# A mixture-of-experts kernel: ten places for weight blocks, experts written out on TensorE, the second matrix in halves

## What was changed

There is a tenth place (9) at the head of one large tensor. Its room comes from the descriptor scratch of the GpSimd queue, set to 2048, and from small tensors that move into others. The places are given out in turn: matrix 3e+i of a layer goes to place (3e+i) mod 10 of a list (HOMES). So the second matrix of expert e takes the place of the first of e-3, the third that of the second, and the first of expert e+1 that of the third of e-3. Gate and up need not be neighbours, and whichever has the lower address is loaded first. The second matrix is loaded in two halves of 1 MiB, each with a semaphore of its own, and TensorE's product of gate and up waits and signals in halves too. The 16 experts of each layer are written out on TensorE. The first matrix of expert 3 of layer 0 is loaded during the mixer.

```diff
-NSLOT = 9
+NSLOT = 10
 RING = 6
 LATE0 = 3200
-SETS = [[(4, 5, 0), (6, 7, 8), (1, 2, 3)], [(6, 7, 8), (0, 1, 2), (3, 4, 5)]]
+HOMES = [[4, 5, 0, 6, 7, 8, 1, 2, 3, 9], [6, 7, 8, 1, 5, 0, 3, 9, 4, 2]]
 
 
 def load_plan():
@@ -90,17 +90,17 @@
     plan += [(("ada", 6 + i), s) for i, s in enumerate((1, 2, 3, 4))]
     plan += [(("ada", 12), 1), ((0, 1, 0), 6), (("ada", 13), 2), (("ada", 10), 5), (("ada", 11), 0), ((0, 1, 1), 7),
              (("ada", 14), 3), ((0, 0, 0), 4), ((0, 0, 1), 5), ((0, 1, 2), 8), ((0, 0, 2), 0)]
-    plan += [((0, e, i), SETS[0][e % 3][i]) for e in range(2, EXPERTS) for i in range(3)]
-    plan += [(("ada", 15), 1), (("ada", 16), 2), (("ada", 17), 3), (("out1", 0), 4), (("out1", 1), 5), (("ada", 18), 0),
-             (("ada", 19), 1), (("ada", 20), 2), (("ada", 21), 3), ((1, 0, 0), 6), ((1, 0, 1), 7), (("ada", 22), 4),
-             (("ada", 23), 5), ((1, 1, 0), 0), ((1, 1, 1), 1), ((1, 1, 2), 2), ((1, 0, 2), 8)]
-    plan += [((1, e, i), SETS[1][e % 3][i]) for e in range(2, EXPERTS) for i in range(3)]
+    plan += [((0, e, i), HOMES[0][(3 * e + i) % NSLOT]) for e in range(2, EXPERTS) for i in range(3)]
+    plan += [(("ada", 15), 3), (("ada", 16), 9), (("ada", 17), 4), (("out1", 0), 5), (("out1", 1), 0), (("ada", 18), 1),
+             (("ada", 19), 2), (("ada", 20), 3), (("ada", 21), 9), ((1, 0, 0), 6), ((1, 0, 1), 7), (("ada", 22), 4),
+             ((1, 1, 0), 1), ((1, 1, 1), 5), (("ada", 23), 2), ((1, 1, 2), 0), ((1, 2, 0), 3), ((1, 2, 1), 9),
+             ((1, 0, 2), 8), ((1, 2, 2), 4)]
+    plan += [((1, e, i), HOMES[1][(3 * e + i) % NSLOT]) for e in range(3, EXPERTS) for i in range(3)]
...
-        ring = sb("ring", [P, RING, 4096])
+        BIG = 9152 + 128 + 3 * KD * T
+        arena = sb("arena", [P, 4096 * (RING + 1) + BIG])
+        spare = arena[:, 0:4096]
+        ring = arena[:, 4096:4096 * (RING + 1)].rearrange("p (s n) -> p s n", s=RING)
...
+        lgt = con[0:20, K_MASK + D:K_MASK + D + TT * P]
...
+        big = arena[:, 4096 * (RING + 1):]
...
-        unit_in = [sem(f"slot_filled{i}") for i in range(NSLOT)]
-        gu_in, down_in = ([sem(f"{n}_in{j}") for j in range(3)] for n in ("gate_up", "down"))
+        unit_in = {i: sem(f"slot_filled{i}") for i in range(NSLOT) if not RING <= i < NSLOT - 1}
+        first_in, down_in = ([sem(f"{n}_in{j}") for j in range(4)] for n in ("first_matrix", "down"))
+        second_in, second_in2 = ([sem(f"{n}_in{j}") for j in range(3)] for n in ("second_matrix", "second_matrix_rest"))
...
+        def at(s):
+
+            return 4096 * (s + 1) if s < RING else 4096 * (RING + 1) + LATE0 + 4096 * (s - RING) if s < NSLOT - 1 else 0
+
+        def gate_first(l, e):
+
+            return at(SLOT[(l, e, 0)]) < at(SLOT[(l, e, 1)])
+
+        def gate_and_up(l, e):
+
+            a, b = sorted(at(SLOT[(l, e, i)]) for i in range(2))
+            whole = arena[:, :]
+            return bass.AP(whole.tensor, whole.offset + a, [whole.ap[0], (b - a, 2), (1, 4096)])
+
+        def expert_fills(l, e, n):
+
+            per_layer = len(range(e % n, EXPERTS, n))
+            return 16 * (l * per_layer + e // n + 1)
...
             def fill_expert(l, e, i):
 
-                name = (l, e, i)
-                sp.dma_start(slot(name, KD if i < 2 else KF), expert_unit(l, i, e))\
-                    .then_inc((gu_in if i < 2 else down_in)[e % 3], 16)
+                if i == 0:
+                    sp.dma_start(slot((l, e, i), KD), expert_unit(l, i, e)).then_inc(first_in[e % 4], 16)
+                elif i == 1:
+                    for half in range(2):
+                        fill_half(l, e, half)
+                else:
+                    sp.dma_start(slot((l, e, i), KF), expert_unit(l, i, e)).then_inc(down_in[e % 4], 16)
+
+            def fill_half(l, e, half):
+
+                ks = slice(KD // 2 * half, KD // 2 * (half + 1))
+                sp.dma_start(slot((l, e, 1), KD)[:, ks, :], expert_unit(l, 1, e)[:, ks, :])\
+                    .then_inc((second_in, second_in2)[half][e % 3], 16)
+
+            def through(l, e):
+
+                return sp.value_load(tab[l][0:1, e + 1:e + 2], min_val=1, max_val=MAXCH)
 
             def fill_rest(l):
 
                 sp.wait_ge(M[l]["table_ready"], l + 1)
                 for e in range(3, EXPERTS):
-                    chunks = sp.value_load(tab[l][0:1, e - 2:e - 1], min_val=1, max_val=MAXCH)
-                    for i in range(3):
-                        sp.wait_ge(M[l]["gu_done" if i < 2 else "down_done"], chunks)
-                        fill_expert(l, e, i)
+                    chunks = through(l, e - 3)
+                    for half in range(2):
+                        sp.wait_ge(M[l][("gu_half", "gu_done")[half]], chunks)
+                        fill_half(l, e, half)
+                    fill_expert(l, e, 2)
+                    sp.wait_ge(M[l]["down_done"], chunks)
+                    if e < EXPERTS - 1:
+                        fill_expert(l, e + 1, 0)
...
+                if name == ("out0", 1):
+                    fill_expert(0, 3, 0)
...
+            fill(("ada", 15))
+            chunks13 = through(0, 13)
+            sp.wait_ge(M[0]["gu_done"], chunks13)
+            fill(("ada", 16))
+            fill(("ada", 17))
+            sp.wait_ge(M[0]["down_done"], chunks13)
+            fill(("out1", 0))
+            sp.wait_ge(M[0]["gu_done"], through(0, 14))
+            fill(("out1", 1))
+            chunks15 = through(0, 15)
             sp.wait_ge(M[0]["gu_done"], chunks15)
-            for i in range(2):
-                fill(("out1", i))
+            fill(("ada", 18))
             sp.wait_ge(M[0]["down_done"], chunks15)
-            fill(("ada", 18))
-            for i in range(19, 22):
+            fill(("ada", 19))
...
-            unit_free(sp, (1, 2, 0))
-            fill_expert(1, 2, 0)
+            for i in range(2):
+                unit_free(sp, (1, 2, i))
+                fill_expert(1, 2, i)
             sp.wait_ge(E("tm_tr"), 4 * TT)
             fill_expert(1, 0, 2)
-            for i in range(1, 3):
-                unit_free(sp, (1, 2, i))
-                fill_expert(1, 2, i)
+            unit_free(sp, (1, 2, 2))
+            fill_expert(1, 2, 2)
+            unit_free(sp, (1, 3, 0))
+            fill_expert(1, 3, 0)
...
-                def expert(j, lo, hi, both_filled, filled):
-
-                    s = SETS[l][j]
-                    wgu, wd = (ring, late)[s[0] >= RING][:, s[0] % RING:s[0] % RING + 2], slot((l, j, 2), KF)
+                def expert(e, lo, hi):
+
+                    wgu, wd = gate_and_up(l, e), slot((l, e, 2), KF)
                     with pe.Fori(lo, hi) as g:
                         g1, g2 = pe.snap(g + 1), pe.snap(g + 2)
                         pe.wait_ge(m["chunk_ready"], g1)
-                        pe.wait_ge(gu_in[j], both_filled)
-                        gate_up(wgu, range(KD)).then_inc(m["gu_done"], 1)
+                        pe.wait_ge(first_in[e % 4], expert_fills(l, e, 4))
+                        pe.wait_ge(second_in[e % 3], expert_fills(l, e, 3))
+                        gate_up(wgu, range(KD // 2)).then_inc(m["gu_half"], 1)
+                        pe.wait_ge(second_in2[e % 3], expert_fills(l, e, 3))
+                        gate_up(wgu, range(KD // 2, KD)).then_inc(m["gu_done"], 1)
                         rows_ready(g1)
                         gather(g2)
                         scatter()
                         sample_sums().then_inc(m["scattered"], 1)
                         pe.wait_ge(m["hid_turned"], g1)
-                        pe.wait_ge(down_in[j], filled)
+                        pe.wait_ge(down_in[e % 4], expert_fills(l, e, 4))
                         down(wd)
 
-                def bounds_of(group, n):
-
-                    word = pe.value_load(bounds[l][0:1, group], min_val=0, max_val=2 ** 24 - 1)
-                    return [pe.snap(((word >> (6 * i)) & 63).with_bounds(min_val=0, max_val=MAXCH)) for i in range(n + 1)]
-
-                with pe.Fori(0, EXPERTS // 3) as ep:
-                    both_filled, filled = ([pe.snap(n * (ep + SET_FILLS[l][j])) for j in range(2)] for n in (32, 16))
-                    b = bounds_of(bass.ds(ep, 1), 3)
-                    for j in range(3):
-                        expert(j, b[j], b[j + 1], both_filled[min(j, 1)], filled[min(j, 1)])
-                lo, hi = bounds_of(slice(5, 6), 1)
-                expert(0, lo, hi, *[n * (SET_FILLS[l][0] + EXPERTS // 3) for n in (32, 16)])
+                for e0 in range(0, EXPERTS, 3):
+                    n = min(3, EXPERTS - e0)
+                    word = pe.value_load(bounds[l][0:1, e0 // 3:e0 // 3 + 1], min_val=0, max_val=2 ** 24 - 1)
+                    b = [pe.snap(((word >> (6 * i)) & 63).with_bounds(min_val=0, max_val=MAXCH)) for i in range(n + 1)]
+                    for j in range(n):
+                        expert(e0 + j, b[j], b[j + 1])
...
-    nc = bacc.Bacc("TRN2", target_bir_lowering=False, num_devices=1)
```

(52 more changed lines are left out.)

## The computation

```python
def hier_moe(h, w_coarse, b_coarse, w_fine, b_fine, w_gate, w_up, w_down):
    ...
    for g in range(MOE_GROUPS):
        hid = jax.nn.silu(jnp.einsum('td,edf->tef', t, w_gate[g])) * jnp.einsum('td,edf->tef', t, w_up[g])
        out = out + jnp.einsum('tef,efd->td', hid * comb[:, g, :, None], w_down[g])
    return out.reshape(B, L, D)
...
def trunk(x, c, s_gla, s_conv, s_pool, start_pos, p):
    for layer in range(DEPTH):
        ...
        shift, scale, gate = ada_mod(c, p['w_ada'][layer, 0], p['b_ada'][layer, 0])
        ...
        x = layer_norm(ALPHA * x + (1 + gate) * m, ...)
        ...
        m = hier_moe(h, ...)
        x = layer_norm(ALPHA * x + (1 + gate) * m, ...)
```

## Baseline

| what | before |
|---|---|
| time, median of 3 | 816.46 us (815.68 to 821.22) |
| the profiled execution | 816.55 us, span 814.7 us |
| TensorE busy | 712.5 us (87%) |
| mean granted clock of TensorE | 0.953 |
| moved by DMA | 281.54 MB, mean 346 GB/s |
| in the chain that ended last | PE 61%, DMA 25%, DVE 6% |
| products of gate and up (L740) | 3136 matmuls: 49 chunks of 64 |

### Its profile

The page is one execution under the profiler, slowest core; times in us unless marked ns, Lnnn a source line. Parts: engine busy times, 40 slices in busy tenths (PEclk is TensorE's granted clock), DMA queues, the critical chain, the costliest instruction groups (busy, mean ns, idle before and its releaser), DMA issues.

```text
span 814.7 us, 22075 instructions
## 1 busy us (share of the span) xinstructions
PE 712.5 (87%) x9473; PEld 452.9 (56%) x9474; DVE 282.6 (35%) x703; ACT 227.1 (28%) x404; POOL 126.8 (16%) x211
## 2 busy tenths in 40 slices
PE   3898999899999999777678988988999999869592
PEld 2577887576555555344344557755555555535351
DVE  1138998832841111111111175157112121101017
ACT  1134767411612222111111243033222222112120
POOL 0080587700010111000000000000111010101000
PEclk9999999799999999899989999999999999989887
DMA  9999632798992999999999999997599999999921
GB/s 310 390 239 377 239 112 104 247 333 301 408 413 83 410 418 422 423 419 425 424 416 425 402 381 388 413 413 315 218 417 428 422 418 425 420 423 423 418 107 53
DMA packets 64238, 281.54 MB, mean 346 GB/s; under 512 B 2989, under 2 KB 3603, under 8 KB 55990
## 3 DMA queue, kind: packets, MB, share of 16 engines
q1 hardware_dynamic: 61474, 273.88, 85.2%
q0 software_dynamic: 2048, 5.86, 2.3%
q10 hardware_dynamic: 676, 1.24, 0.5%
HBM read 278.54 MB, written 3.37 MB: 346 GB/s over the span
## 4 chain that ended last, share of the span: by engine, by line
PE 61%; DMA 25%; DVE 6%; SPq 3%; ACT 2%; issue 1%; DVEq 0%; ACTq 0%
PE bank L740 18%; DMA ring<-in_w_up 11%; DMA big<-in_w_up 7%; PE bank L1017 7%; PE bank L749 7%; PE bank L879 7%; PE bank L719 5%; PE bank L778 5%; DMA ring<-in_w_in_even 4%; PE bank L586 4%; DMA ring<-in_w_ada 2%; SPq L480 2%; DVE big L1364 1%; PE bank L897 1%; PE bank L769 1%
## 5 line engine op out<-in xcount | busy, mean ns | idle before, releaser
L740 PE MATMUL bank<-ring,big 128*32 128x256 f32 x2112 | 131.3, 405 | 27.7 <-DMA ring<-in_w_up 24.2
L1829 DVE SCALAR_TENSOR_TENSOR big<-big,bank 128x128 f32<-128x128 f32 x49 | 17.0, 347 | 324.6 <-ACT big L1312 324.6
L740 PEld LDWEIGHTS bank<-ring,big 128*32 128x32 f32 x2112 | 72.3, 117 | 82.6 <-DMA ring<-in_w_up 27.1
L1966 POOL TENSOR_TENSOR big<-t 128x192 f32<-128x192 f32 x51 | 26.4, 517 | 525.3 <-PE bank L719 397.8
L740 PE MATMUL bank<-big 128*32 128x256 f32 x1024 | 68.2, 426 | 24.3 <-DMA big<-in_w_up 20.6
L879 PE MATMUL bank<-big,ring 128*128 128x264 f32 x320 | 74.1, 389 | 2.2 <-DMA ring<-in_w_in_even 2.2
L719 PE MATMUL bank<-htm,big 128*32 128x256 f32 x1224 | 75.5, 379 | 0.0
L1315 ACT ACTIVATE big<-bank 128x256 f32<-128x256 f32 x49 | 18.8, 384 | 199.4 <-PE bank L749 199.4
L879 PEld LDWEIGHTS bank<-big,ring 128*128 128x128 f32 x320 | 59.9, 190 | 14.0 <-ACT big L1150 2.5
L740 PEld LDWEIGHTS bank<-big 128*32 128x32 f32 x1024 | 36.4, 122 | 54.5 <-issue 21.4
L1312 ACT ACT_TABLE_LOAD x49 | 62.9, 1283 | 6.7 <-DVE chunk_table L1801 5.8
(11 more groups left out here) (259 smaller groups left out, 733.7 us busy)
## 6 DMA issues: line engine op xcount, KB each, us to landing
ring<-in_w_ada SPq DMA_DIRECT2D x24, 2048.0 KB, 15.8
ring<-in_w_gate SPq DMA_DIRECT2D x21, 2048.0 KB, 20.3
ring<-in_w_up SPq DMA_DIRECT2D x21, 2048.0 KB, 24.8
ring<-in_w_down SPq DMA_DIRECT2D x21, 2048.0 KB, 26.0
big<-in_w_gate SPq DMA_DIRECT2D x11, 2048.0 KB, 20.8
big<-in_w_up SPq DMA_DIRECT2D x11, 2048.0 KB, 25.4
big<-in_w_down SPq DMA_DIRECT2D x11, 2048.0 KB, 26.6
ring<-in_w_in_even SPq DMA_DIRECT2D x5, 2048.0 KB, 31.6
```

The costliest lines, as they stand in the source:

```text
L740: last = mm(GU[C * q:C * (q + 1), :].rearrange("p (a j i) -> p a j i", a=2, j=KF), hgc[:, C * k:C * (k + 1)], cols, start=(k == 0), stop=( ...
L1966: v.tensor_tensor(flat, all_r, all_b[:, :, bass.ds(g, 1)].broadcast_to([P, 2 * TT, C]), ALU.mult)\
```

## A guess before measuring

The weight stream (422 GB/s) was taken to bound the expert stages. Per layer 5.0 + 1.7 us, plus 2.6 to 3.2, make some 9: 816.5 - 18, less 2 us of gain for costs; forecast 799 us, range 792 to 815.

## On the chip

The edit cost 1.1% of the run time.

The change made the kernel slower: 825.28 us (median of 4, 823.88 to 828.1) against 816.19 us (median of 4), a ratio of 1.0109 with a 95% interval of 1.0064 to 1.0154. The forecast was 799 us, in a range of 792 to 815. The profiled execution after has a span of 823.0 us, 8.3 us more than before.

The account below looks back on a forecast made before the run.

Parts of the forecast that it names:

- extra waits, new code at each expert and the smaller scratch: Whole kernel: costs of the change, put at 2 us together and taken off the forecast gain of 18 us.
- The rival that was named: Expert stages: code fetches at 16 entries, 2.4 us each, add 38 us a layer; about 830 us; slower by over 1%: 0.10.
- the tenth place filled in time that was lost before: Expert stages' weight stream: the tenth place is filled in empty time, so 5.0 us of each layer's stream are done beforehand.
- an earlier restart: Expert stages: releasing half a place after half a gate-and-up product restarts the weight stream about 1.7 us sooner per layer.
- beginning a product on half of its second matrix: TensorE, last wait for a second matrix: starting on its first half gives 2.6 to 3.2 us a layer.
- the terms for them: Expert stages, the halves: restart 1.7 us sooner and 2.6 to 3.2 us at the last wait, in each layer.
- the term for the place: Expert stages: the tenth place, filled in empty time, takes 5.0 us off each layer's stream.
- the 18 us: Both layers' expert stages: each layer ends some 9 us earlier, forecast as 816.5 - 18 before 2 us of costs.

## Looking back

### Why the prediction was wrong

**The main cause.** 799 us were forecast and 825.28 measured. The change is slower because it takes room for its tenth place of weights from GpSimd's descriptor scratch, which it sets to 2048, and GpSimd's loads are then held up. With a scratch of 2048 alone, the kernel before took 834.29 us instead of 814.91, 19.4 us more. Issuing the 14 routing loads from the sync engine instead of GpSimd brought the kernel after from 825.28 to 798.99 us, and the kernel before only from 814.91 to 812.43. In the trace after, GpSimd pauses before eleven loads of many small pieces, 54.7 us in all; it had 28.9 us to spare; the rest delays its part of the convolution, then ScalarE, whose five tap buffers are full, and then TensorE, which stands still for 20.8 us in the first mixer. The experts start 23.1 us later. The Trainium skill, "DMA: Bandwidth & Descriptors", section "SWDGE vs HWDGE vs iDMA", says that for loads issued by GpSimd the engine writes the descriptors itself into rings in SBUF, and that those issued by the sync engine do without such rings. The runs agree: the pauses shrink from 53.2 to 28.3 us as the scratch goes from 2048 to 4096, and the routing loads' pauses are gone once the sync engine issues them. That a full ring is what holds GpSimd is the reading that fits; no run looks at the ring itself.

**The step that failed.** The prediction took off 2 us for "extra waits, new code at each expert and the smaller scratch". The smaller scratch was the term that failed: put in alone it costs 19.4 us, and by the run with the loads moved some 24. No row of the trace before shows a price for it, but the trace did show what was exposed: 12 loads of many pieces on GpSimd between 42 and 55 us with only four loads of biases among them, and an idle time of 28.9 us behind them as the margin. The prediction neither counted the loads nor looked at that margin, and looked for the effect of the change in the expert stages alone.

**The rival that was named.** The slow side was put at about 830 us, from code fetches at each of the written-out experts. The number was near, the mechanism wrong: written out alone, the experts cost 0.25% (0.08 to 0.41), some 2 us. Entering an expert without a wait takes no longer than another chunk, or 0.18 us longer at every third expert. The pause of 2.4 us at the first expert of layer 1, from which the 830 us were worked out, is there in the loop and in the written-out code alike (2.40 and 2.41 us), so it was no price of straight code. The Trainium skill, "Runtime: NRT & Kernel Launch", section "Instruction fetch mechanics", says that fetching ahead is sequential and that a taken branch out of the window stops for a fetch. By that rule straight code should not stop, and the trace agrees: the outer loop's pauses of 0.4 us are gone. The instruction queue moved 0.92 MB instead of 0.46, and the kernel was not faster for it.

**The stream's idle time.** The prediction had the tenth place filled in time that was lost before (5.0 us a layer) and an earlier restart (1.7), and 2.6 to 3.2 us more from beginning a product on half of its second matrix. Its terms add up to 18.6 to 19.8 us; it writes 18. With the 2 us taken off, 18 would give 800.5 us and the terms themselves 798.7 to 799.9, so the 799 rest on the terms. Measured by the traces from the first expert on, the change brings 7.2 us up to the second layer's experts and 7.6 us behind that, 14.8 us; measured against two other traces of the kernel before it would be 11.5 to 12.9. By timed runs it is 13.4 us: 7.0 from the halves (the terms for them say 8.6 to 9.8) and 6.5 from the tenth place together with the written-out code (the term for the place says 10). The mechanism held, and the gain was some three quarters of what was forecast. With the routing loads moved to the sync engine, the kernel after took 798.99 us, beside the 799 us that were forecast. That is in part luck: 2.5 us of it come from moving the loads, which helps the kernel before as well, and the kernel before was over 1 us faster in that session.

**Where the rest of the 18 us went.** Layer 0's last wait for weights ends 7.3 us earlier, counted from the layer's first product (206.38 to 199.12 us), layer 1's only 4.8 us (204.24 to 199.41 us); the products behind these waits end 7.1 and 5.7 us earlier. One part is visible: with the change the full stream runs at 418 GB/s instead of 422 to 423. The windows view of the kernel before and after:

```profile
310.00:430.00 120.00, 95.16 (x1544) 52.52 (x1540) 16.27 (x44) 19.72 (x31) 9.93 (x22) 0.90 1.01 422
610.00:750.00 140.00, 130.18 (x2340) 75.86 (x2336) 23.68 (x64) 31.38 (x49) 14.45 (x32) 0.98 1.01 423
```

```profile
310.00:430.00 120.00, 98.57 (x1668) 59.61 (x1670) 17.04 (x46) 23.06 (x35) 10.86 (x24) 0.93 1.02 418
610.00:750.00 140.00, 135.32 (x2444) 80.93 (x2440) 25.13 (x68) 32.49 (x52) 15.38 (x34) 0.98 1.01 418
```

One per cent of some 190 us of full stream is about 2 us a layer. With the second matrix whole it was 421 and 419 GB/s, and in the kernel before with nothing but the experts written out 420 and 421, so both the halves and the written-out code seem to have a share. The rest of layer 1's shortfall is open.

**Not settled.** The hold costs 19.4 us in the kernel before and some 24 us in the kernel after. The intervals of the ratios leave each uncertain by 3 to 5 us, and one profiled execution's opening lies up to 3 us from another's, so neither the times nor the traces decide whether the difference is real.

### What to carry to other kernels

Memory taken from a scratch or a queue is not free room: before taking it, find who uses it, count the loads with many small pieces, and compare the pauses they may get with the idle time of the engine that issues them. An engine with 15% of busy time was here the longest path of a whole stage, because it issued loads in the same order of work as its arithmetic. Here the same loads cost nothing on the sync engine, which has no arithmetic behind them. And a change in several parts is best timed part by part: 19 us or more of loss hid a gain of 13.

### What the runs showed of the hardware

- With a scratch of 2048, a load of about 1,024 pieces (128 partitions, 8 pieces each) was held when another went before it: pauses of 1.6 to 9.4 us. In the kernel after, the pauses behind the two loads of the states are 9.2 and 7.2 us, where such a load takes 8.8 us from issue to landing, and those behind the routing weights 4.3 us on average, where such a load takes 4.8. The second store of the new states has a pause of 9.3 us too. With 4096, two or three loads go out between pauses. With the normal size there was no pause. A load of few pieces (a bias) was never held.
- The 14 routing loads on the sync engine's queue cost nothing there, 812.43 against 814.91 us, and the scratch of 4096 gave 812.21 against 815.19. Both small gains (0.3% and 0.45%) are beyond their intervals and were not explained.
- The second matrix in transfers of 1 MiB instead of 2, together with the written-out code, went with 1% less bandwidth in the full stream, 418 against 422 to 423 GB/s. With the transfers whole it was 421 and 419, with the written-out code alone 420 and 421.
- While TensorE stood idle for 20.8 us its granted clock fell from 1.00 (90 to 100 us) to 0.50 (110 to 120 us), and the first 32 matmuls behind the pause took 8.88 us instead of 7.39.
